# Compressed attention for two head pairs at a time

## What was changed

The compressed branch runs for two pairs at once: scores of pairs 0 and 1 ahead of the chosen scores of pair 0, those of pairs 2 and 3 ahead of the chosen scores of pair 2. Its tiles grow from 4 to 8 rows of 15 scores a token, both masks are copied once into a doubled layout, the turned probabilities fill 128 partitions in place of 64, and the compressed values are made four times in place of twice. Three copies of the compressed keys and values become one. On VectorE the low half of weight slab 7 moves ahead of the rotation of row 0 and that of slab 8 ahead of the unfolding of the rotated row; on ScalarE the lead of slab 7 moves ahead of a copy. On TensorE the sums of the compression (`four_eyes`) move ahead of the first window scores, and the turn of row 3 moves behind the chosen scores of pair 1.

```diff
@@ -828,9 +828,10 @@
     Xk, Xv = carve(16 * 2 * NC + 2), carve(16 * 2 * NC + 2)
     hid, hidT = carve(2, T), carve(4, 32)
     four_eyes = carve(2 * NC)
-    kcT, vcmp = carve(16), carve(HD)
-    cs, cp = carve(4, 16), carve(TT, 2, 32)
-    ctop, csumc, cscale = carve(4), carve(4), carve(4)
+    kc_vc = carve(2 * HD)
+    kcT, vcmp = kc_vc[:, 0:NC], kc_vc[:, HD:2 * HD]
+    cs, cp = carve(8, 16), carve(TT, 4, 32)
+    ctop, csumc, cscale = carve(8), carve(8), carve(8)
     pcT = carve(T)
     w1_last = carve(D)
     assert pos[0] <= NKEYS * T
@@ -1389,11 +1390,14 @@
             pe.wait_ge(*nsa_step("tops", j - 1, 0))
         else:
             pe.wait_ge(S(st, "hidden_sb"), 3)
-        for hh in range(2):
-            h_ = slice(HD * hh, HD * hh + HD)
-            for g, tt in enumerate((1, 0)):
-                pe.matmul(ps[:, 3 + hh, 384 + 16 * g:384 + 16 * g + NC], q[h_, tt * P:(tt + 1) * P], kcT[h_, 0:NC],
-                          start=True, stop=True)
+        if j % 2 == 0:
+            for jj in range(2):
+                q_ = nsa_queries(j + jj)
+                for g, tt in enumerate((1, 0)):
+                    c = 384 + 16 * (2 * g + jj)
+                    for hh in range(2):
+                        h_ = slice(HD * hh, HD * hh + HD)
+                        pe.matmul(ps[:, 3 + hh, c:c + NC], q_[h_, tt * P:(tt + 1) * P], kcT[h_, 0:NC], start=True, stop=True)
         scores_tensor(pe, q, nrope[:, 1, 0:T], 3).then_inc(S(st, "scores"), 1)
 
     def nsa_turn_tensor(pe, st, j, br):
@@ -1402,10 +1406,10 @@
             pe.wait_ge(*nsa_step("probsT_sb", j, 1))
         turn_probs_tensor(pe, br, 1 if j < 3 else 5).then_inc(S(st, "probsT"), 1)
 
-    def nsa_turn_compressed_tensor(pe, st, j):
-        pe.wait_ge(S(st, "cprobs"), j + 1)
+    def nsa_turn_compressed_tensor(pe, st, n):
+        pe.wait_ge(S(st, "cprobs"), n + 1)
         for g, tt in enumerate((1, 0)):
-            mm = pe.transpose(ps[0:HD, 0 if j < 3 else 4, tt * P:(tt + 1) * P], cp[:, g, :, :].rearrange("p h c -> p (h c)"), eye)
+            mm = pe.transpose(ps[:, 0, tt * P:(tt + 1) * P], cp[:, g, :, :].rearrange("p h c -> p (h c)"), eye)
         mm.then_inc(S(st, "cprobsT"), 1)
 
     def nsa_values_tensor(pe, st, j, br):
@@ -1416,10 +1420,10 @@
             pe.wait_ge(S(st, "rope"), 4)
         values_tensor(pe, br, nv[:, br, :], nv[:, 2 + br, :], br == 1, False)
         if br == 0:
-            pe.wait_ge(S(st, "cprobsT_sb"), j + 1)
+            pe.wait_ge(S(st, "cprobsT_sb"), j // 2 + 1)
             for hh in range(2):
-                mm = pe.matmul(ps[HD * hh:HD * hh + HD, 7, 0:T], vcmp[32 * hh:32 * hh + NC, :],
-                               pcT[32 * hh:32 * hh + NC, :], start=False, stop=True)
+                k_ = slice(HD * (j % 2) + 32 * hh, HD * (j % 2) + 32 * hh + NC)
+                mm = pe.matmul(ps[HD * hh:HD * hh + HD, 7, 0:T], vcmp[k_, :], pcT[k_, :], start=False, stop=True)
             mm.then_inc(S(st, "o"), 1)
 
     def nsa_tensor(pe, st):
@@ -1459,22 +1463,23 @@
         turn(2, 6)
         compress(1, 2)
         compress(1, 3)
-        nsa_window_scores_tensor(pe, st, 0)
         pe.wait_ge(S(st, "hidden_sb"), 2)
         for kv in range(2):
             for kt in range(2):
                 c = (kv * 2 + kt) * 32
                 mm = pe.matmul(ps[:, 1, c:c + 2 * NC], hid[:, kv, kt * P:(kt + 1) * P], four_eyes, start=True, stop=True)
         mm.then_inc(S(st, "hidden"), 1)
+        nsa_window_scores_tensor(pe, st, 0)
         split_project(pe, ps[:, 0, 0:T], st, 10)
         pe.wait_ge(S(st, "hiddenT_sb"), 1)
         for g in range(2):
             for kt in range(2):
                 pe.matmul(ps[HD * g:HD * g + HD, 1, 0:NC], small_("w2k")[:, kt * HD:(kt + 1) * HD],
                           hidT[:, kt, g * NC:(g + 1) * NC], start=(kt == 0), stop=(kt == 1))
-        for g in range(2):
+        for n in range(4):
+            g = n % 2
             for kt in range(2):
-                mm = pe.matmul(ps[32 * g:32 * g + NC, 1, HD:2 * HD], hidT[:, 2 + kt, g * NC:(g + 1) * NC],
+                mm = pe.matmul(ps[32 * n:32 * n + NC, 1, HD:2 * HD], hidT[:, 2 + kt, g * NC:(g + 1) * NC],
                                small_("w2v")[:, kt * HD:(kt + 1) * HD], start=(kt == 0), stop=(kt == 1))
         mm.then_inc(S(st, "hidden"), 1)
         nsa_window_scores_tensor(pe, st, 1)
@@ -1483,10 +1488,11 @@
         split_project(pe, ps[:, 0, T:2 * T], st, 11).then_inc(S(st, "raw"), 1)
         for j in range(3):
             nsa_turn_tensor(pe, st, j, 1)
+            nsa_chosen_scores_tensor(pe, st, j + 1)
             if j == 0:
                 turn(3, 7)
-            nsa_chosen_scores_tensor(pe, st, j + 1)
-            nsa_turn_compressed_tensor(pe, st, j)
+            if j % 2 == 0:
+                nsa_turn_compressed_tensor(pe, st, j // 2)
             nsa_values_tensor(pe, st, j, 1)
             nsa_turn_tensor(pe, st, j, 0)
             if j < 2:
@@ -1496,7 +1502,6 @@
         pe.wait_ge(*nsa_step("tops", 3, 0))
         out(0)
         nsa_values_tensor(pe, st, 3, 1)
-        nsa_turn_compressed_tensor(pe, st, 3)
         out(1)
         nsa_turn_tensor(pe, st, 3, 0)
         out(2)
@@ -1514,16 +1519,16 @@
             b = 1 if j < 3 else 5
             act.activation(prT[:, br, :, :], ps[:, b:b + 2, 0:384], ACT.Copy).then_inc(S(st, "probsT_sb"), 1)
 
-        def turned_compressed(j):
-            act.wait_ge(S(st, "cprobsT"), j + 1)
-            act.activation(pcT[0:HD, :], ps[0:HD, 0 if j < 3 else 4, 0:T], ACT.Copy).then_inc(S(st, "cprobsT_sb"), 1)
+        def turned_compressed(n):
+            act.wait_ge(S(st, "cprobsT"), n + 1)
+            act.activation(pcT[:, :], ps[:, 0, 0:T], ACT.Copy).then_inc(S(st, "cprobsT_sb"), 1)
 
         def exps(j, br):
             act.wait_ge(*nsa_step("tops", j, br))
             exps_scalar(act, br).then_inc(S(st, "exps"), 1)
 
-        def exps_compressed(j):
-            act.wait_ge(S(st, "ctops"), j + 1)
+        def exps_compressed(n):
+            act.wait_ge(S(st, "ctops"), n + 1)
             act.activation(cs[:, :, 0:NC], cs[:, :, 0:NC], ACT.Exp).then_inc(S(st, "cexps"), 1)
 
         def out(j):
@@ -1546,8 +1551,8 @@
         take("v", 1, vcomp_raw[:, :, :].rearrange("p a t -> p (a t)"))
         fox_out_scalar(act, 3)
         lead_scalar(act, st, 6)
+        lead_scalar(act, st, 7)
         take(1, 2, nraw[:, 1, :])
-        lead_scalar(act, st, 7)
         lead_scalar(act, st, 8)
         act.wait_ge(S(st, "nv"), 1)
         act.activation(nv[:, :, :].rearrange("p (a b) c -> p a (b c)", a=2), ps[:, 3:5, 0:T], ACT.Copy).then_inc(S(st, "nv_sb"), 1)
@@ -1564,9 +1569,7 @@
         act.preload_act_table(ACT.Exp)
         exps(0, 1)
         act.wait_ge(S(st, "hidden"), 4)
-        act.activation(kcT[:, 0:NC], ps[:, 1, 0:NC], ACT.Copy)
-        act.activation(vcmp[0:NC, :], ps[0:NC, 1, HD:2 * HD], ACT.Copy)
-        act.activation(vcmp[32:32 + NC, :], ps[32:32 + NC, 1, HD:2 * HD], ACT.Copy).then_inc(S(st, "hidden_sb"), 1)
+        act.activation(kc_vc, ps[:, 1, 0:2 * HD], ACT.Copy).then_inc(S(st, "hidden_sb"), 1)
         lead_scalar(act, "out0", 0)
         exps_compressed(0)
         exps(0, 0)
@@ -1576,10 +1579,12 @@
                 out(j - 1)
             turned(j, 1)
             exps(j + 1, 1)
-            turned_compressed(j)
-            exps_compressed(j + 1)
+            if j % 2 == 0:
+                turned_compressed(j // 2)
             turned(j, 0)
             exps(j + 1, 0)
+            if j == 1:
+                exps_compressed(1)
             if j < 2:
                 fox_split_scalar(act, 2 * j)
                 fox_split_scalar(act, 2 * j + 1)
@@ -1588,7 +1593,6 @@
         out(2)
         turned(3, 1)
         lead_scalar(act, "out0", 2)
-        turned_compressed(3)
         lead_scalar(act, "out0", 3)
         turned(3, 0)
         lead_scalar(act, "out0", 4)
@@ -1597,8 +1601,8 @@
             lead_scalar(act, "out0", c)
 
     def nsa_vector(v, own, st):
-        add_ = table("cmpadd").rearrange("p (a c) -> p a c", a=4)[:, :, 0:NC]
-        mul_ = table("cmpmul").rearrange("p (a c) -> p a c", a=4)[:, :, 0:NC]
+        masks8 = [qk_raw[:, n, 0:P] for n in range(2)]
+        add_, mul_ = (m.rearrange("p (a c) -> p a c", a=8)[:, :, 0:NC] for m in masks8)
         c4 = cs[:, :, 0:NC]
 
         def low(j):
@@ -1633,28 +1637,28 @@
             v.wait_ge(*nsa_step("scores", j, br))
             tops_vector(v, br, 3 + 2 * br).then_inc(S(st, "tops"), 1)
 
-        def tops_compressed(j):
-            v.wait_ge(*nsa_step("scores", j, 0))
-            if j:
-                v.wait_ge(S(st, "cprobs"), j)
-            own(v.tensor_tensor(c4.rearrange("p (g h) c -> p g h c", g=2),
-                                ps[:, 3:5, 384:416].rearrange("p h (g c) -> p g h c", g=2)[:, :, :, 0:NC],
-                                add_.rearrange("p (g h) c -> p g h c", g=2), ALU.add))
+        def tops_compressed(n):
```

(38 more changed lines are left out.)

## What the kernel has to compute

```python
def nsa_compress(t, pe, w1, w2):            # t: (b, g, s, d)
    ch = t.reshape(b, g, s // CMP_STRIDE, CMP_STRIDE, d)
    blk = jnp.concatenate([ch[:, :, :-1], ch[:, :, 1:]], axis=3) + pe
    blk = blk.reshape(b, g, blk.shape[2], CMP_LEN * d)
    return jax.nn.gelu(blk @ w1) @ w2       # 15 keys or values a group
...
sc = jnp.einsum('bgrqd,bgcd->bgrqc', qb, kc) * scale
pc = masked_softmax(sc, cmp_end[None, :] <= qpos[:, None])
oc = jnp.einsum('bgrqc,bgcd->bgrqd', pc, vc)
...
o = gb[..., 0:1] * oc + gb[..., 1:2] * osl + gb[..., 2:3] * ow
```

## The kernel as it stood

| what | before |
|---|---|
| median time of 3 runs | 1951.26 us (1949.79 to 1952.34) |
| the profiled execution: time, span | 1951.26 us, 1949.4 us |
| TensorE matmul busy | 1896.7 us (97% of the span) |
| VectorE busy | 1376.9 us (71%) |
| ScalarE busy | 1026.8 us (53%) |
| chain that ended last, by engine | TensorE 89%, VectorE 7%, ScalarE 2% |

### Its profile

How to read it: one execution, slowest core, us unless ns; L and a number is a source line. 1 busy time by engine, 2 the same in 40 slices (tenths; PEclk the granted TensorE clock), 3 DMA queues, 4 the chain that set the end, 5 groups by cost and what they waited for, 6 DMA issues and landing times.

```text
span 1949.4 us, 32917 instructions
## 1 busy us (share of the span) xinstructions
PE 1896.7 (97%) x11504; PEld 1653.2 (85%) x11504; DVE 1376.9 (71%) x2824; ACT 1026.8 (53%) x1720; POOL 334.6 (17%) x147
## 2 busy tenths in 40 slices
PE   7988999999999999999999999999999999999998
PEld 6866887788788889998899999988999988888886
DVE  6575556566655568898997699926778876666666
ACT  5565456555644456666435456665555553333333
POOL 0000000000000000000000168886666600000000
PEclk9999999999999999999999999999999999999999
DMA  5523755543355544443444445554444455555554
GB/s 217 185 77 108 225 184 164 172 145 116 109 192 185 186 149 157 147 141 109 137 135 154 159 138 175 177 192 151 141 143 146 144 173 194 194 194 193 193 191 153
DMA packets 85437, 314.12 MB, mean 161 GB/s; under 512 B 9616, under 2 KB 9744, under 8 KB 84880
## 3 DMA queue, kind: packets, MB, share of 16 engines
q1 hardware_dynamic: 85328, 312.65, 48.1%
HBM read 311.56 MB, written 1.05 MB: 160 GB/s over the span
## 4 chain that ended last, share of the span: by engine, by line
PE 89%; DVE 7%; ACT 2%; issue 1%; DMA 0%; SPq 0%; DVEq 0%; ACTq 0%
PE ps L415 23%; PE ps L281 15%; PE ps L400 13%; PE ps L2602 9%; PE ps L1861 6%; PE ps L2606 4%; PE ps L2775 3%; PE ps L2417 3%; PE ps L784 2%; PE ps L1930 2%; DVE wsplit L265 1%; PE ps L431 1%; PE ps L2246 1%; PE ps L2233 1%; PE ps L1875 1%
## 5 line engine op out<-in xcount | busy, mean ns | idle before, releaser
L259 ACT ACTIVATE wsplit<-ring 128x1024 fp32r<-128x1024 f32 x572 | 604.1, 1058 | 505.0 <-PE ps L415 265.4
L265 DVE TENSOR_TENSOR wsplit<-ring,wsplit 128x1024 fp32r<-128x1024 f32 x438 | 539.7, 1235 | 303.0 <-ACT wsplit L259 301.7
L415 PE MATMUL ps<-wsplit,gsplit 128*128 128x512 f32 x1992 | 456.5, 390 | 0.0
L415 PEld LDWEIGHTS ps<-wsplit,gsplit 128*128 128x128 f32 x1992 | 373.3, 188 | 81.2 <-issue 4.0
L265 POOL TENSOR_TENSOR wsplit<-ring,wsplit 128x1024 fp32r<-128x1024 f32 x134 | 320.4, 2396 | 700.3 <-ACT wsplit L259 700.3
L281 PE MATMUL ps<-hsplit,wsplit 128*128 128x256 f32 x2856 | 362.7, 286 | 8.0 <-DVE wsplit L265 3.6
L281 PEld LDWEIGHTS ps<-hsplit,wsplit 128*128 128x128 f32 x2856 | 347.4, 191 | 18.0 <-issue 9.0
L400 PE MATMUL ps<-wsplit,hsplit 128*128 128x512 f32 x1248 | 301.2, 397 | 14.3 <-DVE wsplit L265 12.5
L400 PEld LDWEIGHTS ps<-wsplit,hsplit 128*128 128x128 f32 x1248 | 234.2, 190 | 66.1 <-issue 14.1
L2602 PE MATMUL ps<-hsplit,wsplit 128*128 128x512 f32 x736 | 267.8, 405 | 0.0
L2606 PE MATMUL ps<-hsplit,wsplit 128*128 128x256 f32 x736 | 206.6, 281 | 0.0
(11 more groups left out here) (328 smaller groups left out, 1921.7 us busy)
## 6 DMA issues: line engine op xcount, KB each, us to landing
ring<-in_weights SPq DMA_DIRECT2D x572, 512.0 KB, 3.3
work<-in_weights SPq DMA_DIRECT2D x8, 512.0 KB, 4.5
work<-in_tables SPq DMA_DIRECT2D x1, 1995.0 KB, 12.1
xT<-in_x SPq DMA_DIRECT2D x1, 1024.0 KB, 4.9
work<-in_decay SPq DMA_DIRECT2D x2, 512.0 KB, 4.7
work<-in_subkeys SPq DMA_DIRECT2D x1, 1024.0 KB, 6.8
out_x<-work SPq DMA_DIRECT2D x2, 512.0 KB, 2.6
work<-in_small SPq DMA_DIRECT2D x1, 591.0 KB, 5.6
```

The costliest lines, as they stand in the source:

```text
L259: act.activation(wsplit[:, n % RING, 0, :], slab(s), ACT.Copy).then_inc(S("split", "lead"), 1)
L265: eng.tensor_tensor(wsplit[:, n % RING, 1, :], slab(s), wsplit[:, n % RING, 0, :], ALU.subtract).then_inc(S("split", RESTS[stream][0]), 1)
L415: mm = pe.matmul(YR[:, tt, half * 512:(half + 1) * 512], gsplit[:, slot, b, tt * P:(tt + 1) * P], wsplit[:, n, a, half * 512:(half + 1) * ...
```

## Measured

The kernel needs nearly the same time, 0.16% less.

| | before | after |
|---|---|---|
| median of 20 runs | 1952.45 us (1949.79 to 1953.63) | 1949.86 us (1947.23 to 1952.34) |
| ratio | | 0.9984, 95% interval 0.9978 to 0.999 |
| the profiled execution: time, span | 1951.26 us, 1949.4 us | 1947.58 us, 1945.8 us |

The two profiled executions stand 3.6 us apart in their spans; the one of after is among the quickest of its 20 runs, so its trace shows a good case and not the typical one.

A forecast was written before the change was run, and what follows sets the result against it. VectorE was taken to limit the late attention, then a full TensorE the output projection; 0.4 us at its start plus 0.3 us inside gave about 0.7 us, so 1950.5 us, between 1947.2 and 1952.7.

The forecast's parts named there:

- main term: Start of the output projection after the second attention: forecast to come 0.4 us earlier, out of about 0.7 us in all.
- Late in the attention VectorE is the limit, and only what brings the output projection forward counts, plus what leaves TensorE's list there.: Late second attention: VectorE busy 15.29 of 16 us, then TensorE full for 23 of 23 us with the output projection.
- Each half of a compressed round grows by about 0.2 us with twice the elements.: VectorE's compressed rounds: six operations after an exponential (1.26 us) and three before (some 0.7 us) each gain about 0.2 us.
- The round taken away ahead of pair 0's output only leaves a hole of 1.3 us.: VectorE's round at 133.84 us only fills time until pair 0's output arrives; removing it leaves about 1.3 us empty.
- The sums ahead of the window scores let the table load start sooner.: Early in the attention: compression sums ahead of window scores let the 1.28 us table load start sooner, by no stated amount.
- Pair 0's chosen scores end no sooner, as longer products stand ahead of them.: TensorE, early: longer small products and doubled value products delay these scores, which gate the next exponentials; no gain.
- the low halves' order: Early in the attention: the new order of the weights' low halves closes about 0.4 us.
- Of the 2 us of VectorE's work next to nothing reaches the end: the hole and the longer small products eat it up.: By the last window probabilities VectorE loses about 2 us of work, but not all of it on the path.
- Within the output projection one compressed turn less brings 0.3 us.: TensorE's list inside the output projection: one turn less saves 0.3 us.

## Review

### Why the prediction was right in its time and too small in its main term

The forecast was 1950.5 us, some 0.7 us or under 0.1% below the 1951.26 us known then; measured were 1949.86 us and a ratio of 0.9984, 2.6 us below a median of 1952.45 us. That the time itself came within 0.7 us is partly luck: the kernel before turned out 1.2 us slower than its first three runs, and the gain more than three times as large. The main cause of the 2.6 us is an earlier start of the output projection: in the profiled executions its last forerunner, the turn of the last window probabilities, starts at 149.24 us in place of 151.23 us. Of these 1.99 us the change moved 1.80 us, as 0.19 us stood between the two traces already at the first turn of a row (92.14 and 92.33 us). The forecast had 0.4 us for this term.

The change has two parts: the pairing, and the reorderings (two low halves of weights ahead on VectorE, a lead ahead on ScalarE, and on TensorE the compression sums ahead of the first window scores and the turn of row 3 behind pair 1's chosen scores). With the pairing alone, counted from the first row turn, the last window turn came 0.68 us earlier; the reorderings on top of it brought the other 1.12 us. In the median neither part alone is clear of the noise (1951.56 us with the pairing, 1951.93 us with the reorderings, beside 1952.24 us), where the whole change is; so this division rests on one trace each.

- *Late in the attention VectorE is the limit, and only what brings the output projection forward counts, plus what leaves TensorE's list there.* Right for the work (the clock, below, counted besides): VectorE's busy time from 136 to 152 us fell from 15.29 to 13.12 us, and TensorE stayed full for 23 of 23 us behind it.
- *Each half of a compressed round grows by about 0.2 us with twice the elements.* Right: the six operations went from 1.26 us to 1.48 us (141.71 to 143.19 us), the three from 0.64 us to 0.84 us. One operation on 60 elements a partition took 0.22 us, on 120 it takes 0.28 us; so one operation for two pairs is cheaper than two. The Trainium skill (VectorE: DVE Perf Modes, The TRN2 errata) puts it as a fixed cost of each instruction beside that of its elements; this trace agrees.
- *The round taken away ahead of pair 0's output only leaves a hole of 1.3 us.* Right: a wait of 1.39 us stands there.
- *The sums ahead of the window scores let the table load start sooner.* Right, and left without a size: it starts 2.30 us earlier (116.27 to 113.97 us) and the first exponentials 1.65 us earlier (117.56 to 115.91 us). Before, the chain that ended last ran through this load.
- *Pair 0's chosen scores end no sooner, as longer products stand ahead of them.* This step failed: they end 0.97 us sooner (120.70 in place of 121.67 us), 0.78 us counted from the first row turn. The terms were mis-sized. The doubled value products cost 0.03 us (0.41 to 0.44 us), the doubled compressed scores put the next row off by 0.37 us more and not by 0.65 us, and the projection ahead of both starts 1.34 us earlier, 0.70 us of it by the earlier rotation (0.51 us from the first row turn; the low halves' order was put at 0.4 us) and 0.64 us by the compression sums, 1.08 us long, which now stand in the wait for that rotation (1.23 us before). With the reorderings alone the turn of row 3 came 0.82 us earlier, counted from the first row turn, and 0.85 us where idle products, whose results nobody uses, were added late in the attention; with the pairing alone it came 0.23 us later, and there the chosen scores did end 0.37 us later.
- *Of the 2 us of VectorE's work next to nothing reaches the end: the hole and the longer small products eat it up.* Too small: with the pairing alone 0.91 us were won behind the turn of row 3. The small products ahead of pair 2's chosen scores grew from 0.63 to 1.07 us, less than the 1.3 us forecast, and VectorE, which had waited 0.45 us for these scores, no longer waits for them. How much of the reorderings' part arrives at the end when they stand alone is open, since the clock fell in between in both traces of them.
- *Within the output projection one compressed turn less brings 0.3 us.* It is 0.34 us, of which the next chunk gave 0.23 us back.
- Not in the forecast: TensorE's clock. In the kernel before, the granted clock fell to 0.50 and 0.73 (152 to 154 and 154 to 156 us) over the first chunk of the output projection, which took 4.07 us in place of 2.77 us. In the changed kernel's profiled execution the fall came at 140 to 146 us, where VectorE was the limit: a stretch there took 8.49 us, and 8.48 us with the pairing alone, whose trace has no fall. So the chain ran 1.60 us quicker at the start of the output projection. Three idle products in each of five TensorE waits of the kernel before kept the clock up in its trace, left its schedule where it was (58.88 us from the first row turn to the last window turn) and lowered the median from 1952.38 to 1950.39 us.

The clock's mean level is not what made the changed kernel faster: its 3 runs with a mean granted clock of 0.998 have a median of 1947.59 us, where 8 of the kernel before, taken beside the experiments, have 1950.69 us, and at 0.996 it is 1949.08 us (6 runs) and 1952.22 us (18 runs). How often a fall lies over the output projection in either kernel isn't shown, as the mean doesn't tell its place. So of the 2.6 us, about 1.9 us are found in the schedule (1.80 us and 0.11 us within the output projection), and the rest stays open.

The Trainium skill (TensorE: Matmul & The Clock Gate, Part 1) says that the clock follows how busy TensorE has been and that its timing differs from run to run of one kernel. On the second point the runs agree: 54 recorded runs of the kernel before had mean granted clocks from 0.993 to 0.998. The place of the fall was seen in one trace of each kernel, at 150 to 156 us before and at 140 to 146 us after, each time with the same loss of 1.70 us.

### What to carry to other kernels

Work that waits for nobody belongs into a wait that stands ahead of it: 1.08 us of sums moved into a wait of 1.23 us brought what followed some 0.64 us forward, though nothing was taken out. Taking work off a busy engine pays only up to the next thing that it waits for from elsewhere (here a hole of 1.39 us), so each piece taken out has to be followed to its next wait. And where TensorE comes out of a stretch of short bursts and waits into dense products, look at the granted clock there first: three idle products in each of five waits, shorter than the waits, lowered the median by 2.0 us here (ratio 0.9991, 0.9982 to 1.0), where seven, which outlast the wait, gave nothing that can be measured (1951.97 us beside 1952.24 us).

### What was not expected of the hardware

Doubled small products can be far from twice the time: 16 instructions of the compressed values, written to four groups of partitions, took 0.44 us where 8, written to two, took 0.41 us; for the compressed scores it was 0.97 us and 0.63 us. An idle product of 128x128 stands as two instructions in the profile and cost about what a turn of that size costs: three took 0.83 to 0.94 us and seven 1.83 us, where six instructions of turns took 0.82 to 0.88 us. And a wait doesn't decide a fall by itself: behind a wait of 2.1 us (ended at 128.67 us in the changed kernel, at 129.92 us with the reorderings alone and at 130.14 us with these and idle products) the clock stayed up in the first and fell in the other two.
